# Delta rule: the inverse of a head kept whole, with zeros over the diagonal, and one product with it per head

### Which function is being tuned?

```python
def gated_delta_rule_chunked(q, k, v, beta, g):
    ...
    a = jnp.einsum('bhnid,bhnjd->bhnij', k_beta, k) * decay
    a = jnp.where(strict, a, 0.0) + jnp.eye(c, dtype=a.dtype)
    u = lax.linalg.triangular_solve(a, v_beta, left_side=True, lower=True, unit_diagonal=True)
    w = lax.linalg.triangular_solve(a, k_beta * jnp.exp(gc)[..., None],
                                    left_side=True, lower=True, unit_diagonal=True)
    qk = jnp.einsum('bhnid,bhnjd->bhnij', q, k) * decay
    ...
    def step(state, inp):
        q_c, k_c, u_c, w_c, qk_c, gc_c = inp
        v_new = u_c - jnp.einsum('bhck,bhkv->bhcv', w_c, state)
        o = (jnp.einsum('bhck,bhkv->bhcv', q_c * jnp.exp(gc_c)[..., None], state)
             + jnp.einsum('bhij,bhjv->bhiv', qk_c, v_new))
        g_last = gc_c[..., -1]
        k_dec = k_c * jnp.exp(g_last[..., None] - gc_c)[..., None]
        state = state * jnp.exp(g_last)[..., None, None] + jnp.einsum('bhck,bhcv->bhkv', k_dec, v_new)
        return state, o
```

### Which lines change?

The blocks `TT` and `far` of a head become the two column halves of one 128 x 128 buffer per head (`whole`), whose lower left quarter is filled with zeros. The two products per head that made v_new become one with this buffer. The last subtraction of the inverse on VectorE (`inv_TT`, last level) is cut in two by rows, so that its lower half goes straight to its place in `far`, and ScalarE's copy of that half is gone. GpSimd writes the zeros. X moves to another buffer, and v_new with it.

```diff
--- before.py
+++ after.py
@@ -257,10 +257,17 @@
 
         blk = {}
         for _tt in range(NT):
-            for _n, _home in (("dec", ("dec", 0)), ("far", ("dec", 1)), ("T", ("T", 0)), ("A", ("T", 1)),
-                              ("TT", ("TT", 0)), ("A far", ("TT", 1)), ("X", ("X", 0))):
+            for _n, _home in (("dec", ("dec", 0)), ("X", ("dec", 1)), ("T", ("T", 0)), ("A", ("T", 1)),
+                              ("A far", ("TT", 1))):
                 blk[_n, _tt] = buf[_home[0], _tt, _home[1]][:, :, :].rearrange("p a b -> p (a b)")\
                     .rearrange("p (h c) -> p h c", c=HALF)
+
+
+        whole = [at("whole0", [P, HEADS, P], -10),
+                 nc.alloc_sbuf_tensor_at("whole1", [P, HEADS, P], F32, offset=low_parts + 3 * 2048)]
+        for _tt in range(NT):
+            blk["TT", _tt], blk["far", _tt] = whole[_tt][:, :, 0:HALF], whole[_tt][:, :, HALF:P]
+        v_new = {(_tt, _h): buf["X" if _h else "dec", _tt, 1] for _tt in range(NT) for _h in range(2)}
 
         hidden1 = hid1[:, :, :].rearrange("p a b -> p (a b)")
         hidden2 = hid2[:, :, :].rearrange("p a b -> p (a b)")
@@ -445,6 +452,7 @@
         dec_exp = sem("dec_exp")
         inv_first = sem("inv_first")
         inv_level = sem("inv_level")
+        low_zero = sem("low_zero")
         rhs_done = sem("rhs_done")
         kdec_done = sem("kdec_done")
         o_done = sem("o_done")
@@ -757,7 +765,7 @@
                     b = tp_bank(("far", tt), "A")
                     for hh in range(HEADS):
                         last = nc.tensor.matmul(b[up, hh * HALF:hh * HALF + HALF], blk["X", tt][low, hh, :],
-                                                blk["TT", tt][low, hh, :], start=True, stop=True)
+                                                blk["far", tt][low, hh, :], start=True, stop=True)
                     last.then_inc(tp_done, 1)
                 for tt in range(NT):
                     now = slice(tt * P, tt * P + P)
@@ -770,22 +778,19 @@
                                 (o, qT[:, hh, now], memory_s[:, hh, :]) for o, hh in zip(four(b), heads(hg))])
                     for hg in range(2):
                         pe.wait_ge(rhs_done, 2 * tt + hg + 1)
+                        pe.wait_ge(low_zero, tt + 1)
                         result(("far", tt))
-                        b = tp_bank(("vnew", tt, hg), "A")
-                        for k, hh in enumerate(heads(hg)):
-                            x, cols = buf["A", tt, hg], slice(k * P, k * P + P)
-                            nc.tensor.matmul(b[up, cols], blk["TT", tt][up, hh, :], x[up, k, :], start=True, stop=True)
-                            last = nc.tensor.matmul(b[low, cols], blk["far", tt][:, hh, :], x[:, k, :], start=True,
-                                                    stop=True)
-                        last.then_inc(tp_done, 1)
+                        small_products(("vnew", tt, hg), "A", lambda b: [
+                            (o, whole[tt][:, hh, :], buf["A", tt, hg][:, k, :])
+                            for k, (o, hh) in enumerate(zip(four(b), heads(hg)))])
                     for hg in range(2):
                         result(("vnew", tt, hg))
                         small_products(("o", tt, hg), "D", lambda b: [
-                            (o, buf["qk", tt, hg][:, k, :], buf["X", tt, hg][:, k, :]) for k, o in enumerate(four(b))])
+                            (o, buf["qk", tt, hg][:, k, :], v_new[tt, hg][:, k, :]) for k, o in enumerate(four(b))])
                         if tt == 0:
                             pe.wait_ge(kdec_done, hg + 1)
                             small_products(("state", 0, hg), "A", lambda b: [
-                                (o, kdec[hg][:, k, :], buf["X", tt, hg][:, k, :]) for k, o in enumerate(four(b))])
+                                (o, kdec[hg][:, k, :], v_new[tt, hg][:, k, :]) for k, o in enumerate(four(b))])
                 keep_busy(10)
                 pe.wait_ge(xn_done, 2)
                 turn_norm("o", xn)
@@ -1470,12 +1475,10 @@
                 for tt in range(NT):
                     keep_blocks(("X far", tt), blk["X", tt], low)
                 for tt in range(NT):
-                    result(("inv_TT", tt, len(LEVELS) - 1))
-                    own(nc.scalar.activation(blk["far", tt][low, :, :], blk["TT", tt][low, :, :], ACT.Copy))
                     keep_blocks(("far", tt), blk["far", tt], up, scale=-1.0)
                 for tt in range(NT):
                     for hg in range(2):
-                        keep(("vnew", tt, hg), buf["X", tt, hg][:, :, :])
+                        keep(("vnew", tt, hg), v_new[tt, hg][:, :, :])
                     if tt == 0:
                         for hg in range(2):
                             keep(("state", 0, hg), memory_s[:, 4 * hg:4 * hg + 4, :])
@@ -1844,6 +1847,9 @@
             pool.wait_ge(small_dve, 4)
             own(inverse_root(dnv[:, V_R:V_R + 2, :], dnv[:, V_SS:V_SS + 2, :], dnv[:, V_TMP:V_TMP + 2, :]))
             tell(nc.gpsimd.tensor_scalar(dnv[:, V_R, :], dnv[:, V_R, :], float(P) ** -0.5, None, ALU.mult), rs_ready)
+            for tt in range(NT):
+                pool.wait_ge(tp_free["D"], batch_of["inv_TT", tt, len(LEVELS) - 1][3])
+                tell(nc.gpsimd.memset(blk["TT", tt][HALF:P, :, :], 0.0), low_zero)
             pool.wait_ge(small_dve, 5)
             tell(inverse_root(dnv[:, V_R, :], dnv[:, V_SS, :], dnv[:, V_TMP, :]), rs_ready)
             norm_root("n3")
@@ -2102,6 +2108,11 @@
                     for tt in range(NT):
                         for name, x in (("inv_T", blk["T", tt]), ("inv_TT", blk["TT", tt])):
                             b = batch((name, tt, l))[:, :].rearrange("p (h c) -> p h c", c=HALF)
+                            if (name, l) == ("inv_TT", len(LEVELS) - 1):
+                                own(nc.vector.tensor_tensor(x[up, :, :], x[up, :, :], b[up, :, :], ALU.subtract))
+                                tell(nc.vector.tensor_tensor(blk["far", tt][low, :, :], x[low, :, :], b[low, :, :],
+                                                             ALU.subtract), tp_free["D"])
+                                continue
                             tell(nc.vector.tensor_tensor(x, x, b, ALU.subtract), tp_free["D"])
                             if name == "inv_T" and l < len(LEVELS) - 1:
                                 level(l + 1, tt)
```

### What did one profiled run look like?

One profiled execution on the slowest core, in us unless ns is written; L12 is line 12 of the kernel. 1 busy time (PEld: TensorE's weight loads), 2 busy tenths in 40 slices (PEclk: granted clock), 3 DMA queues, 4 the chain that ended last, 5 costly groups with the idle time before them and its releaser, 6 DMA issues.

```text
span 1949.6 us, 26960 instructions
## 1 busy us (share of the span) xinstructions
PE 1897.9 (97%) x9904; PEld 1567.8 (80%) x9904; DVE 1448.9 (74%) x1263; ACT 1227.2 (63%) x1074; POOL 72.3 (4%) x107
## 2 busy tenths in 40 slices
PE   7999999898999999999999999999999999899999
PEld 6888877786788888888888888888878778788887
DVE  5654656665798898988989888898997656676554
ACT  5544556423677777778777787877777357645442
POOL 0000000000100000000000000000401100000000
PEclk9999999998999999999999999999999999999999
DMA  7974634002699999999999999999995432255552
GB/s 305 366 293 146 223 122 172 2 3 97 263 395 365 399 376 369 405 370 389 365 380 389 361 407 364 388 382 366 389 351 194 174 129 87 91 179 184 194 181 79
DMA packets 76638, 521.12 MB, mean 267 GB/s; under 512 B 8208, under 2 KB 8464, under 8 KB 17296
## 3 DMA queue, kind: packets, MB, share of 16 engines
q1 hardware_dynamic: 72224, 503.27, 67.1%
q0 software_dynamic: 4192, 16.25, 2.1%
q10 hardware_dynamic: 144, 0.52, 0.1%
HBM read 501.14 MB, written 18.87 MB: 267 GB/s over the span
## 4 chain that ended last, share of the span: by engine, by line
PE 75%; DVE 5%; ACT 3%; issue 2%; POOL 1%; DVEq 0%; ACTq 0%; POOLq 0%
PE bank L868 15%; PE bank L863 15%; PE bank L864 15%; PE bank L524 7%; PE bank L525 7%; PE bank L541 7%; PE bank L721 1%; PE bank L885 1%; PE bank L597 1%; ACT w_hi L1334 1%; DVE w_lo L2267 1%; DVE w_lo L1921 1%; DVE kT L2001 0%; PE bank L675 0%; POOL small L1816 0%
## 5 line engine op out<-in xcount | busy, mean ns | idle before, releaser
L2267 DVE TENSOR_TENSOR w_lo<-raw,w_hi 128x2048 fp32r<-128x2048 f32 x336 | 761.8, 2288 | 106.0 <-ACT w_hi L1518 101.7
L1518 ACT ACTIVATE w_hi<-raw 128x2048 fp32r<-128x2048 f32 x336 | 643.1, 1919 | 146.2 <-PE bank L868 146.1
L1921 DVE TENSOR_TENSOR w_lo<-raw,w_hi 128x2048 fp32r<-128x2048 f32 (+2 forms) x136 | 297.6, 2197 | 161.9 <-ACT w_hi L1334 160.7
L1334 ACT ACTIVATE w_hi<-raw 128x2048 fp32r<-128x2048 f32 (+2 forms) x136 | 249.3, 1840 | 167.6 <-PE bank L541 160.4
L863 PE MATMUL bank<-w_hi,xT 128*128 128x512 f32 x896 | 353.7, 395 | 0.0
L864 PE MATMUL bank<-w_hi,xT 128*128 128x512 f32 x896 | 349.2, 390 | 0.0
L524 PE MATMUL bank<-w_hi,xT 128*128 128x512 f32 (+1 forms) x784 | 311.0, 398 | 16.9 <-DVE xT L2601 7.6
L525 PE MATMUL bank<-w_hi,xT 128*128 128x512 f32 (+1 forms) x784 | 305.2, 391 | 0.0
L868 PE MATMUL bank<-w_lo,xT 128*128 128x512 f32 x896 | 240.3, 390 | 0.7 <-DVE w_lo L2267 0.6
L868 PEld LDWEIGHTS bank<-w_lo,xT 128*128 128x128 f32 x896 | 168.0, 188 | 37.2 <-DVE w_lo L2267 2.0
L864 PEld LDWEIGHTS bank<-w_hi,xT 128*128 128x128 f32 x896 | 168.4, 188 | 33.8
(11 more groups left out here) (438 smaller groups left out, 1839.0 us busy)
## 6 DMA issues: line engine op xcount, KB each, us to landing
raw<-in_experts_dram SPq DMA_DIRECT2D x336, 1024.0 KB, 6.9
raw<-in_tiles_dram SPq DMA_DIRECT2D x125, 1024.0 KB, 4.8
rows_in<-zeros POOLq DMA_DIRECT2D x1, 6144.0 KB, 32.7
rows_out<-zeros POOLq DMA_DIRECT2D x1, 5632.0 KB, 55.2
raw<-in_tiles_dram SPq DMA_DIRECT2D x9, 512.0 KB, 3.3
item_rows<-rows_in SPq DMA_DIRECT2D x7, 512.0 KB, 7.3
rows_out<-y_s SPq DMA_DIRECT2D x7, 512.0 KB, 3.8
row<-in_rows_dram SPq DMA_DIRECT2D x1, 1040.0 KB, 14.9
```

The lines of the kernel that those rows point to most:

```text
L1334: nc.scalar.activation(w_hi[:, i % SPL, 0:kc * w], raw[:, i % DENSE, 0:kc * w], ACT.Copy)\
L1518: nc.scalar.activation(w_hi[:, w_slot(j), :], raw[:, raw_slot(j), :], ACT.Copy).then_inc(m_hi, 1)
L1921: nc.vector.tensor_tensor(w_lo[:, i % SPL, 0:kc * w], raw[:, i % DENSE, 0:kc * w], w_hi[:, i % SPL, 0:kc * w], ALU.subtract).then_inc(spli ...
L2267: nc.vector.tensor_tensor(w_lo[:, s, :], raw[:, raw_slot(j), :], w_hi[:, s, :], ALU.subtract).then_inc(m_lo, 1)
```

### How long did it take before?

| | |
|---|---|
| median of 3 runs | 1947.37 us (1945.77 to 1950.11) |
| the profiled execution: its own time | 1951.39 us |
| the profiled execution: its span | 1949.6 us |
| TensorE busy (matmuls) | 1897.9 us, 97% |
| VectorE busy | 1448.9 us, 74% |
| ScalarE busy | 1227.2 us, 63% |
| GpSimd busy | 72.3 us, 4% |
| mean granted TensorE clock | 0.993 of full |

### Faster or slower?

Run time stayed within half a per cent, down by 0.21%.

| | before | after |
|---|---|---|
| median, 20 runs each | 1951.63 us | 1947.22 us (1943.03 to 1950.44) |
| ratio of after to before, 95% interval | 1 | 0.9979 [0.9971, 0.9988] |
| the profiled execution: its span | 1949.6 us | 1945.3 us |
| TensorE busy in the profile | 1897.9 us | 1893.2 us |
| mean granted TensorE clock in the profile | 0.993 | 0.990 |

One of the 20 runs of before was a disturbed one of over 10 ms, which the ratio leaves out; the other 19 lie between 1945.68 and 1954.43 us. The change made the kernel faster by 0.21%, which is 4.1 us of 1951.63, with an interval from 2.3 to 5.7 us.

A forecast was written before the change was run, and what follows sets the result against it. TensorE was taken to set the pace where the change acts. Savings of 3.9 us in tile 0, 0.1 to 0.2 from ScalarE's copy and 1.7 in tile 1 summed to 5.7 us, giving 1941.6 us, range 1938.5 to 1945.0.

The forecast's parts named there:

- The size of the stage's gain: v_new products through the output addition of the second token tile: savings in both tiles sum to 5.7 us.
- 3.9 us from tile 0: v_new products of the first token tile: one full product per head needs about 1.9 us instead of 5.8.
- ScalarE's copy that goes: Ahead of v_new: without the copy of the low block, the stage begins 0.1 to 0.2 us earlier.
- The cap on tile 1: Second token tile: VectorE's right-hand side and other work until 440.05 us limit the output addition's gain to 1.7 us.
- VectorE's 1.4 us of split subtraction: Inverse's last subtraction: an added half-height operation of 0.69 us per tile, charged nothing because tile 0's right-hand side was ready early.
- the absolute time: Whole kernel after the change: 1941.6 us, 0.3% faster, with a range of 1938.5 to 1945.0.
- everything behind the stage moves up whole: Behind the stage: later weight loads and products start from this chain, so they move up whole.
- The forecast of a gain over 0.2%: Whole kernel: faster by over 0.2%, given a chance of 0.74.
- The clock as the doubt: Behind the stage: if full clock doesn't return earlier, work is stretched and up to about 3 us are given back.

### Why was the prediction partly wrong?

**What made the kernel faster.** In the kernel before, v_new cost two products per head, one of 64 rows and one of 128 x 64, in turns, and eight heads took 5.8 us on the chain that ends last. One full product per head takes 1.9 us for eight. With the pairs kept but grouped by shape, so that 4 of the 16 changes of shape were left, eight heads took 4.0 us. From these times a change of shape cost 0.14 us, and a product 0.22 us, no less with 64 rows than a full one. So of the 3.9 us saved in tile 0, 2.3 were the price of switching shapes at every product and 1.6 that of the eight extra products. The Trainium skill, TensorEngine Tiling (Array Packing), under Key Properties, says that a change of tiling mode drains the engine; the trace agrees, with 0.17 us of idle weight load ahead of every change of shape and none between products of one shape.

**The size of the stage's gain: right.** The prediction took 3.9 us from tile 0 and 1.7 from tile 1, plus 0.1 to 0.2 us from ScalarE's copy that goes, and summed to 5.7 us. The profiles show 3.87, 1.66 and 0.20. From VectorE's last update of the inverse in tile 0 to its output addition in tile 1 that is 27.02 us before and 21.29 after: 5.73 us. The cap on tile 1 was right too: TensorE waits 1.74 us there for VectorE's right-hand side, and the output addition starts as soon as VectorE is free.

**VectorE's 1.4 us of split subtraction: right to charge nothing.** In the profile after, the first right-hand side was ready 1.0 us before its product, so the added operations lay beside the chain. With the split undone the stage was not shorter but 0.34 us longer, as the first v_new product then waited for the zeros, and no difference of the kernel's time is shown (0.9980 of before against 0.9979).

**The step that failed: the absolute time.** The prediction subtracted 5.7 us from the 1947.37 us of three runs, and gave 1941.6 us with a range of 1938.5 to 1945.0. The time after was 1947.22 us, outside. The term that was off most is the start of the sum: with 20 runs the kernel before stands at 1951.63 us, 4.3 us above the three, and 5.7 us off that is 1945.9, outside already. The three runs had drawn the fast side of a scatter from 1945.68 to 1954.43 us, and the range had no room for it. The other 1.3 us belong to the step that everything behind the stage moves up whole, which is taken up below. The forecast of a gain over 0.2% came out at 0.21%, with an interval from 0.12 to 0.29%, so that part is neither borne out nor refuted.

The scatter goes with the clock: over the executions of all kernels here whose clock is on record, the mean clock ran from 0.987 to 0.996, and within one kernel an execution took 1.2 us more for each 0.001 less (a fit over 144 executions, standard error 0.1). In the two profiles, before ran 385 to 400 us at full clock and after ran the same work at 0.77, which cost it 2.5 us ahead of the first instruction that the change saves. Behind the stage before had 0.53 and after 0.84. The Trainium skill, TensorE: Matmul & The Clock Gate, in What's actually happening, says of a kernel's first products that the point where the clock rises varies, by 500 ns either way. The clock varies between executions of one kernel here too (0.987 to 0.996 in the mean, in the kernel before), and by more: the two profiles differ by microseconds at half clock, in the middle of the kernel.

**The clock as the doubt: its size was right, its use was not.** The prediction allowed up to about 3 us for it, and one stretch cost 2.5 us. But it was treated as something that the change might do to the work behind it. It differs from one execution to the next, at several places, in both kernels: in the profile of the kernel before with three more dummy products behind the stage, the clock was full from 1500 to 1550 us where before had 0.97, and 1.6 us were gained there, a thousand microseconds behind the edit.

**4.1 against 5.7 us: not settled.** The measured gain is 4.1 us with an interval up to 5.7, so the stage's 5.73 us lies at its edge. A cost taken back by the clock was the strongest explanation: after had a mean clock of 0.9917 over its 20 runs, and before 0.9929 in 33 other runs. But in 23 further runs before itself had 0.9916, so the kernel before alone differs as much from set to set. Nor is a gain shown from filling the gap behind the stage with more dummy products, though another of 2.4 us was left. With a delay of 1.6 us put into the new chain, which left it 4.1 us shorter than before's, the kernel was 5.9 us (3.1 to 8.6) faster than before, and with twice the delay, 2.4 us left at full clock, 4.1 us (1.4 to 6.8). At equal mean clock, by the fit above, the kernel after is 5.1 us faster than before, and the two with a delay are 4.9 and 2.6 us faster (estimates, each with a standard error of 0.5 to 0.6); these agree with a stage whose gain reaches the end. Against full transfer stands the kernel with grouped products: its stage was 2.6 us shorter and no gain at the end is shown (0.9993 to 1.0012; at equal clock 0.4 us, standard error 0.6). What the runs show is a stage 5.7 us shorter and an end 2.3 to 5.7 us earlier; whether the rest is only the draws of the clock is open.

### What carries over to other kernels?

Price a small product by its time in the trace, not by the share of the array that it fills: here one full product with zeros in a quarter of it beat two partial ones three to one, and products of one shape should at least stand together. When a second engine feeds the second half of a stage, only as much of the gain counts there as reaches past that engine's last work; read its rows before adding up. And when the expected gain is 0.3%, take the base from as many runs as the scatter needs, and forecast the difference rather than the time.

### What was not expected of the hardware?

- Behind 501 us the two profiled executions ran alike: the lead of after was 4.26 us there and 4.27 at 1924, and the clock fell in the same stretches (0.97 in both from 1500 to 1550 us, 0.93 in both from 1650 to 1700).
- Filling TensorE's idle time of about 3 us behind the stage with three more dummy products, with another of 2.4 us left behind it, did not make either kernel measurably faster (after 0.9979 of before with and without them, before 1.0001 with them), and in one profile the clock still fell behind them, to 0.84 over 11 us.
- A product that used 64 of the 128 rows took 0.22 us, no less than a full one of 0.22 to 0.24, and a change of shape between two products cost 0.14 us more.
